# Gated units: score products of two heads alternate, and levels are gathered by predicated copies from PSUM

## The edit

The two heads of a pair now take turns, level by level, where before one head's seven products came ahead of the other's. The mask product and the six additions go; seven predicated copies take each level's scores, and the diagonal, out of PSUM into a 128x128 tile for each head, wherever the constant mask is not zero. The tiles are set to zero once. PSUM banks come free with the last copy (`dve_pT`), where before they came free with the mask product (`dve_mask`). `PAIRS_TO` holds the same numbers as `pairs_before` did.

```diff
-        pM = (area(7808, 2, 512), area(8832, 2, 512))
+        pM = (area(7808, 2, P), area(8064, 2, P))
...
+        PAIRS_TO = [sum(of <= u for of, _ in UNIT_PAIRS) for u in range(len(UNITS))]
+        def score_banks(n):
+            return 2 + 2 * (n % 2), 3 + 2 * (n % 2)
...
                 if n >= 2:
-                    pe.wait_ge(m["dve_mask"], n - 1)
-                for h in range(2):
-                    r = slice(dim * (h0 + h), dim * (h0 + h) + dim)
-                    bank = 2 + 2 * (n % 2) + h
-                    for lev in range(6):
+                    pe.wait_ge(m["dve_pT"], n - 1)
+                sides = [(slice(dim * h, dim * h + dim), bank) for h, bank in zip((h0, h0 + 1), score_banks(n))]
+                for lev in range(6):
+                    for r, bank in sides:
                         out = ps[:, bank, lev * CH:(lev + 1) * CH].rearrange("p (b m) -> p b m", m=32 >> lev)
                         pe.matmul(out, kX[u % 2][r, lev], half_of(qX[u % 2][r, lev], lev, "p"), start=True, stop=True)
+                for r, bank in sides:
                     ins = pe.matmul(ps[:, bank, 384:512], k[r], q[r], start=True, stop=True)
                 ins.then_inc(m["pe_sc"], 1)
...
-                b = 2 + 2 * (n % 2)
-                s(dve.tensor_tensor(pM[n % 2], ps[:, b:b + 2, :], bc(K["halves"].unsqueeze(1), 2, 512), ALU.mult), m["dve_mask"])
-
-            def summed(n):
-
-                total = pM[n % 2][:, :, 384:512]
+                first, second = score_banks(n)
+                scores = ps[:, first:second + 1]
                 for lev in range(6):
-                    dst = half_of(total, lev, "p h")
-                    s.fence()
-                    s(dve.tensor_tensor(dst, dst, pM[n % 2][:, :, lev * CH:(lev + 1) * CH].rearrange("p h (b m) -> p h b m", m=32 >> lev), ALU.add),
-                      m["dve_pT"] if lev == 5 else None)
+                    if lev:
+                        s.fence()
+                    cols, form = slice(lev * CH, (lev + 1) * CH), dict(m=32 >> lev)
+                    s(dve.copy_predicated(half_of(pM[n % 2], lev, "p h"),
+                                          bc(chosen[:, cols].rearrange("p (b m) -> p b m", **form).unsqueeze(1), 2, CH // form["m"], form["m"]),
+                                          scores[:, :, cols].rearrange("p h (b m) -> p h b m", **form)))
+                s.fence()
+                s(dve.copy_predicated(pM[n % 2], bc(chosen[:, 384:512].unsqueeze(1), 2, P), scores[:, :, 384:512]), m["dve_pT"])
...
+            chosen = K["halves"].bitcast(U32)
+            s(dve.memset(area(7808, 4, P), 0.0))
             dve.wait_ge(m["act_lfr"], 1)
```

More of the change, by code:

```diff
@@ L11 @@
 I32 = mybir.dt.int32
+U32 = mybir.dt.uint32
 AX_X = mybir.AxisListType.X
@@ L343, in hybrid_two_block_kernel @@
             "pool_natB", "pe_tB", "dve_tB", "pool_kt", "dve_qgA", "pe_scA", "dve_pA", "pe_kkB", "dve_nB",
-            "pe_fade", "act_fade", "dve_qk", "pool_qx", "pool_qk", "dve_kv", "pe_tail", "act_tail", "pool_tail", "act_lfr", "dve_lfr", "pe_sc", "dve_mask", "dve_pT", "pe_o", "act_o",
+            "pe_fade", "act_fade", "dve_qk", "pool_qx", "pool_qk", "dve_kv", "pe_tail", "act_tail", "pool_tail", "act_lfr", "dve_lfr", "pe_sc", "dve_pT", "pe_o", "act_o",
             "pe_kv", "dve_state", "pe_inter", "dve_inter",
@@ L562, in hybrid_two_block_kernel @@
         UNIT_PAIRS = [(u, h) for u, (t, g) in enumerate(UNITS) for h in ((0, 2) if g == 0 else (0,))]
-        def pairs_before(u):
-            return sum(n < u for n, _ in UNIT_PAIRS)
+        PAIRS_TO = [sum(of <= u for of, _ in UNIT_PAIRS) for u in range(len(UNITS))]
+        def score_banks(n):
+            return 2 + 2 * (n % 2), 3 + 2 * (n % 2)
         def turned(u):
@@ L1027, in unit_values @@
                     v = ZV + 256 + 64 * o
-                    ins = pe.matmul(ps[:, 7, 64 * o:64 * o + 64], pM[n % 2][:, h, 384:512], z[:, t, v:v + 64], start=True, stop=True)
+                    ins = pe.matmul(ps[:, 7, 64 * o:64 * o + 64], pM[n % 2][:, h], z[:, t, v:v + 64], start=True, stop=True)
                 ins.then_inc(m["pe_o"], 1)
@@ L1867, in _ @@
                 if u >= 2:
-                    pool.wait_ge(m["pe_sc"], pairs_before(u - 1))
+                    pool.wait_ge(m["pe_sc"], PAIRS_TO[u - 2])
                 s(pool.tensor_tensor(qX[u % 2], fades[u % 2][:, 0:6], bc(q_.unsqueeze(1), 6, P), ALU.mult), m["pool_qx"])
@@ L2283, in faded, with picked @@
                 if u >= 2:
-                    dve.wait_ge(m["pe_sc"], pairs_before(u - 1))
+                    dve.wait_ge(m["pe_sc"], PAIRS_TO[u - 2])
                 s(dve.tensor_tensor(kX[u % 2], fades[u % 2][:, 0:6], bc(turned(u)[1].unsqueeze(1), 6, P), ALU.mult), m["dve_qk"])
-            def masked(n):
+            def picked(n):
                 dve.wait_ge(m["pe_sc"], n + 1)
@@ L2319, in _ @@
             for n, (u, h0) in enumerate(UNIT_PAIRS):
-                masked(n)
-                summed(n)
+                picked(n)
                 if u + 2 < len(UNITS) and (n + 1 == len(UNIT_PAIRS) or UNIT_PAIRS[n + 1][0] > u):
```

## The program it belongs to

```python
def _gated_linear_chunked(q, k, v, log_f):     # c = 64 tokens in a chunk
    gc = jnp.cumsum(log_f, axis=3)
    causal = jnp.tril(jnp.ones((c, c), dtype=bool))[:, :, None]
    def step(state, inp):
        q_n, k_n, v_n, g_n = inp
        diff = g_n[:, :, :, None, :] - g_n[:, :, None, :, :]
        decay = jnp.exp(jnp.where(causal, diff, -jnp.inf))
        scores = jnp.einsum('bhcd,bhsd,bhcsd->bhcs', q_n, k_n, decay)
        o = jnp.einsum('bhcs,bhsv->bhcv', scores, v_n) + ...
```

## Baseline

| | before |
|---|---|
| time, median of 3 runs | 1302.86 us |
| profiled execution: time, span | 1309.69 us, 1307.9 us |
| TensorE busy | 1215.8 us (93%) |
| VectorE busy | 900.5 us (69%) |
| ScalarE, GpSimd busy | 655.2 us, 86.4 us |
| the chain that ended last | PE 63%, issue 17%, DVE 12%, ACT 5% |
| of it the level products, L1014 | 3% |
| level products, first and last start | 128.6 and 182.2 us |

### One profiled run, no edit

One profiled execution on the slowest core, in us unless ns is written; L12 is line 12 of the kernel. 1 busy time (PEld: TensorE's weight loads), 2 busy tenths in 40 slices (PEclk: granted clock), 3 DMA queues, 4 the chain that ended last, 5 costly groups with the idle time before them and its releaser, 6 DMA issues.

```text
span 1307.9 us, 22970 instructions
## 1 busy us (share of the span) xinstructions
PE 1215.8 (93%) x8942; PEld 1154.5 (88%) x8942; DVE 900.5 (69%) x1522; ACT 655.2 (50%) x994; POOL 86.4 (7%) x79
## 2 busy tenths in 40 slices
PE   6999989999998999997998989999899898999995
PEld 6998889888988999997996789999899778999995
DVE  5764565355747788777586678877676766787775
ACT  5763103234445566555564455655465545565552
POOL 0064213010000000000000000000000000000000
PEclk9989559899999999998997999999999889999997
DMA  9531001044424555535421345555453213455541
GB/s 353 172 109 65 1 33 49 1 145 169 165 70 150 195 208 217 195 108 205 152 97 49 108 151 182 206 194 192 142 190 118 92 33 130 148 209 197 178 152 47
DMA packets 37680, 182.40 MB, mean 139 GB/s; under 512 B 4320, under 2 KB 4592, under 8 KB 29296
## 3 DMA queue, kind: packets, MB, share of 16 engines
q1 hardware_dynamic: 36896, 178.63, 38.8%
q0 software_dynamic: 720, 2.88, 0.7%
HBM read 180.45 MB, written 1.05 MB: 139 GB/s over the span
## 4 chain that ended last, share of the span: by engine, by line
PE 63%; issue 17%; DVE 12%; ACT 5%; DMA 3%; POOL 1%; SPq 0%; POOLq 0%; DVEq 0%; ACTq 0%
PE ps L619 16%; PE ps L620 15%; PE ps L621 15%; DVE w_lo L1924 4%; PE ps L1014 3%; ACT w_hi L1419 2%; DMA raw<-in_win 2%; DVE xn L1942 2%; PE ps L1274 1%; PE ps L1114 1%; DVE hT_lo L1934 1%; DVE arena L2527 1%; PE ps L1125 1%; PE ps L1124 1%; DVE res L1999 1%
## 5 line engine op out<-in xcount | busy, mean ns | idle before, releaser
L1924 DVE TENSOR_TENSOR w_lo<-raw,w_hi 128x1024 fp32r<-128x1024 f32 (+4 forms) x246 | 390.2, 1595 | 119.1 <-ACT w_hi L1419 118.4
L619 PE MATMUL ps<-hT_hi,w_hi 128*128 128x256 f32 x1440 | 410.0, 285 | 13.8 <-DVE w_lo L1924 6.7
L1419 ACT ACTIVATE w_hi<-raw 128x1024 fp32r<-128x1024 f32 (+4 forms) x246 | 330.8, 1352 | 150.8 <-PE ps L621 127.5
L620 PE MATMUL ps<-hT_lo,w_hi 128*128 128x256 f32 x1440 | 405.1, 281 | 0.0
L621 PE MATMUL ps<-hT_hi,w_lo 128*128 128x256 f32 x1440 | 404.6, 281 | 0.0
L619 PEld LDWEIGHTS ps<-hT_hi,w_hi 128*128 128x128 f32 x1440 | 277.4, 193 | 20.2 <-issue 12.2
L620 PEld LDWEIGHTS ps<-hT_lo,w_hi 128*128 128x128 f32 x1440 | 275.7, 191 | 0.0
L621 PEld LDWEIGHTS ps<-hT_hi,w_lo 128*128 128x128 f32 x1440 | 275.4, 191 | 0.0
L619 PE MATMUL ps<-w_hi,hT_hi 128*128 128x378 f32 (+2 forms) x448 | 160.6, 358 | 22.9 <-DVE w_lo L1924 12.2
L619 PE MATMUL ps<-a_hi,w_hi 128*128 128x256 f32 x528 | 148.6, 281 | 10.0 <-DVE a_lo L2054 10.0
L620 PE MATMUL ps<-w_lo,hT_hi 128*128 128x378 f32 (+2 forms) x448 | 156.2, 349 | 0.0
(11 more groups left out here) (331 smaller groups left out, 1418.1 us busy)
## 6 DMA issues: line engine op xcount, KB each, us to landing
raw<-in_ffn_b SPq DMA_DIRECT2D x63, 1024.0 KB, 5.6
raw<-in_ffn_b SPq DMA_DIRECT2D x63, 512.0 KB, 3.7
raw<-in_win SPq DMA_DIRECT2D x32, 756.0 KB, 4.6
raw<-in_win SPq DMA_DIRECT2D x20, 776.0 KB, 5.8
raw<-in_wo SPq DMA_DIRECT2D x24, 512.0 KB, 4.2
raw<-in_wk SPq DMA_DIRECT2D x8, 512.0 KB, 3.7
raw<-in_wv SPq DMA_DIRECT2D x8, 512.0 KB, 4.4
raw<-in_wout SPq DMA_DIRECT2D x8, 512.0 KB, 4.7
```

What stands on the lines that cost most here:

```text
L619: pe.matmul(out, a_hi_, b_hi, start=start, stop=False)
L620: pe.matmul(out, a_hi_, b_lo, start=False, stop=False)
L1419: act.activation(w_hi[:, slot, lo:hi], raw[:, slot, lo:hi], ACT.Copy).then_inc(hi_done[part], 1)
L1924: dve.tensor_tensor(w_lo[:, slot, lo:hi], raw[:, slot, lo:hi], w_hi[:, slot, lo:hi].bitcast(F32), ALU.subtract).then_inc(lo_done[part], 1)
```

## Expected

TensorE was taken to bound the stage: 19 us saved over 8 pairs, less 2 to 3 us of hand-overs and up to 0.5 us of zeroing, plus about 0.4 us at the last pair, about 16 us: 1286 us, range 1276 to 1294.

## Timing with the edit

Faster: a run takes 1.2% less time than it did.

The changed kernel took 1283.82 us, the median of 20 runs (1275.53 to 1300.09); the kernel before took 1300.55 us in 20 runs of its own. The ratio is 0.9876, with a 95% interval from 0.9849 to 0.9903: 16.1 us less, between 12.6 and 19.6 us. The two medians lie 16.7 us apart; the ratio leaves out one of the 20 runs, 1300.09 us, as slow. The profiled execution took 1285.76 us.

The account below looks back on a forecast made before the run.

Parts of the forecast that it names:

- a pair would go from 5.5 to 3.1 us: Gated units' stage: a pair's 28 TensorE instructions take 3.1 us instead of 5.5 us, 19 us less for 8 pairs.
- the 0.11 us: Estimated TensorE time per alternating product of 64 columns at clock 0.50, from L1052's 0.07 us at clock 1.00.
- the stage's gain reaches the end: Work behind the stage waits for it, none of it from DMA, so about 16 us should reach the end.
- hand-overs: Passing work between TensorE and VectorE in the stage should cost some 2 to 3 us in all.
- zeroing: Setting the tiles to zero should cost up to 0.5 us.
- a rising clock: Denser TensorE work might bring the clock back to 1.00 sooner and save some 8 us more.
- The way to the other side: Predicated copies near 1 us make the stage VectorE's, about 10 us longer; kernel 1313 us; slower by over 0.5%: chance 0.04.

## Looking back

### Why the prediction was right

The main cause of the 16.1 us (ratio 0.9876) is that the score products of two heads, which read different rows, overlap on TensorE once they alternate. It is shown by two runs with the rest of the change in place. With the order put back and the copies kept, the kernel took 1.0027 of the time before (0.9989 to 1.0065). With the alternating order and banks kept, but both products on one head's rows, a pair's 24 level instructions took 5.38 us in place of 2.83 us, and the kernel 1.0073 of the time before (1.0027 to 1.0118). Alternation alone, without the copies, gave 0.9909 (0.9884 to 0.9935). "The stage" is here the stretch of the gated units, from TensorE's first sum of decays after a wait of 1.93 us to the last product of scores with values.

- That TensorE bounds the stage, and that a pair would go from 5.5 to 3.1 us, a gain of 2.4 us each and 19 us for eight: right, with the size a little too large. A pair went from 5.49 to 3.29 us at a clock of 0.50, 2.2 us each and 17.6 us for eight. The level instructions came out as estimated: 24 of them in 2.63 us, 0.11 us each, where the order before starts one every 0.213 us. What was short is the diagonal: its four instructions took 0.66 us (140.18 to 140.84), and had been counted as 0.11 us each.
- How the 0.11 us was reached is partly luck. It was read from 16 alternating products of 128 columns elsewhere in the kernel, at clock 1.00, which were said to start within 1.16 us, 0.07 us each; doubled for the clock that gives 0.145 us, and it was then cut to 0.11 us for half the columns, with no row behind the cut. But the 1.16 us reach to the end of the last product. The starts lie within 0.89 us, two every 0.112 us, which doubled is 0.11 us for 128 columns; the products of 64 columns then took the same 0.11 us. The two slips cancel: the reading was too high, and fewer columns brought nothing.
- That the stage's gain reaches the end, about 16 us in all: right. At a clock of 0.50 after its first sum of decays, the stage fell from 60.7 to 43.5 us, 17.2 us. Its parts: eight times 2.2 us, less one new wait of 0.67 us for the first pair's copies, plus about 0.5 us from the last pair, where TensorE's wait went from 2.23 to 1.76 us; that makes 17.4 us. The whole kernel gained 16.1 us (12.6 to 19.6 us).
- That VectorE, near 4 us a pair, would come close to TensorE's 4.1 us and hand-overs would cost 2 to 3 us: the copies were sized well, 2.7 us a pair against 2.8 us, but the loss was too large. At 0.50, TensorE waited 0.67 us at the first pair and then not again until the last. With four of six copies left out, a pair took the same 6.15 us with a sum of decays ahead of it and 4.34 us without.
- That zeroing costs up to 0.5 us: it takes 0.48 us on VectorE, at 117.6 us, while TensorE is still at the products of the projection ahead of the stage. It added nothing to the stage. So the gain on the products was put 1.4 us too high and the losses some 2 us too high; that the sum of 16 us came out so close owes something to these errors having opposite signs.
- That a rising clock might save 8 us more: it rose in one of the two profiles of the changed kernel, to 1.00 for pairs four, five and part of six, and the stage was 3.4 us shorter for it, 40.1 against 43.5 us. Part of what it could give went into waits for VectorE, one of them of 2.1 us, ahead of the sixth pair's product with the values, when VectorE had just spent 3.97 us on a split of weights and 2.7 us on that pair's copies. At 1.00 a pair's scores took TensorE 1.78 us, and VectorE's 2.7 us of copies and 0.95 us of scaling are then the longer part.
- The way to the other side, a copy of 1 us: a level copy took 0.34 us in the mean and 0.45 us at the most.

The Trainium skill, "TensorE: Matmul & The Clock Gate", Part 3 on packing small matmuls, says that products whose operands lie in different groups of partitions run concurrently in the array. The traces agree: instructions on different rows start within 0.01 us of each other, and a pair's 28 take 3.29 us. Against 5.49 us that is a factor of 1.67, but the order before already had one overlap in each pair; against the 6.27 us of all products on one head's rows it is 1.91, where complete overlap of two would give 2. The Trainium skill, "TensorEngine Tiling (Array Packing)", PSUM Bottleneck, warns that emptying PSUM may bound the work once TensorE is faster. At 0.50 the traces show that only at the ends of the stage, in waits of 0.67 and 1.76 us (2.23 us before); where the clock rose it shows in the wait of 2.1 us, to which the split of weights contributed.

What stays open: the share of the copies within the gain. Alternation alone gained 11.8 us (8.5 to 15.1), the whole change 16.1 us (12.6 to 19.6), and these intervals overlap. By the traces at 0.50, pairs in the middle of the stage have the same pace with additions as with copies, 6.15 us; the copies save TensorE about 0.5 us at the last pair and 0.5 us at the sixth. At the first pair alternation alone had a wait of 3.93 us, against 0.67 us in the changed kernel, but the clock stood higher in the former, so these two aren't like for like. How often the clock rises in the stage over many runs isn't known either. Nor was it tried whether two heads' products overlap as well when they write the same PSUM bank.

### What to carry to other kernels

Look for runs of small float32 products that fill only 32 or 64 of the 128 rows: if neighbours in program order read different rows (here each head also wrote a bank of its own), they overlap, and the order alone brought a factor of 1.67 for these products. The price is best read from a line of the same kernel that already alternates, scaled by the granted clock of both stretches; take the time from start to start, not to the end of the last one, and don't count on fewer columns being cheaper: here 64 cost as much as 128. Then compare the next engine's time for a unit with TensorE's new time at both clocks: at the low one it may stay hidden, at the high one it may not.

### What the runs showed of the hardware

- Thirty-two rows are as slow as 64. A pair's 24 alternating level instructions take 2.83 us either way at a clock of 0.50.
- One change of rows inside a pair is worth 0.8 us: the order before took 5.49 us, as many instructions of the same shapes without any change of rows 6.27 us. Both start one level instruction every 0.213 us away from the change. In the records of the order before, 14 level instructions start ahead of the first diagonal one, where the program has 12 there: the second head's first product (143.53 us) starts before the first head's diagonal product (143.95 us).
- Behind TensorE's wait of 1.93 us at the stage's start the clock fell from 1.00 to 0.50, at once or some us later, in all eight profiled executions, and in seven it stayed there to the end of the stage; in the kernel before it did so though TensorE was busy for 20.00 of 20.00 us. In the eighth it rose to 1.00 for some 7 us (0.81 and 0.53 in two stretches of 10 us) and fell back, with the same program that stayed at 0.50 in another execution.
- A predicated copy of 128 elements from PSUM with a float32 mask read as integers takes 0.30 us in the coarse levels and 0.44 us in the finest; an addition of as many elements between tiles in SBUF takes 0.29 us when GpSimd is idle.
- Additions that read two tiles in SBUF are held up while GpSimd multiplies 128x768 elements in SBUF; copies out of PSUM are not. With alternation alone GpSimd's product ran from 127.67 to 129.47 us, and the addition that started at 127.71 ended at 129.62 us, 1.91 us in place of 0.29 us. In the kernel before, six additions take 1.93 us without GpSimd's product beside them and 2.60 us with it. In the changed kernel's second profile six level copies take 2.25 us beside it (from 140.90 us) and 2.23 us without (from 166.19 us). So the copies do more for VectorE than their mean says: a pair took 3.9 us beside GpSimd's product and 3.2 us without, and takes 2.7 us in either case now.
